# Hybrid decoder step with experts: all four expert planes added on VectorE, tail scaling and rounding reordered, prefetch kept for block 20

**Profiler page.** The page is one execution under the profiler, slowest core; times in us unless marked ns, Lnnn a source line. Parts: engine busy times, 40 slices in busy tenths (PEclk is TensorE's granted clock), DMA queues, the critical chain, the costliest instruction groups (busy, mean ns, idle before and its releaser), DMA issues.

```text
span 1555.0 us, 38382 instructions
## 1 busy us (share of the span) xinstructions
PE 1498.0 (96%) x16304; PEld 853.0 (55%) x16304; DVE 730.9 (47%) x1619; ACT 242.8 (16%) x443; POOL 104.0 (7%) x136
## 2 busy tenths in 40 slices
PE   8999999999999999999999999999999999999397
PEld 8999999998443334433344334433344333343196
DVE  5357333344445335453354434453344543455474
ACT  5433322232100000000000000000000000001244
POOL 1000000000000000100000000000000000000140
PEclk9999999999999999999999999999999999999699
DMA  7411922353989999999999999999999999999551
GB/s 253 161 55 55 312 83 82 139 196 123 378 330 400 407 409 409 410 396 408 408 410 405 399 406 409 408 391 403 402 403 403 394 401 403 404 401 365 204 183 45
DMA packets 83467, 491.93 MB, mean 316 GB/s; under 512 B 13950, under 2 KB 19174, under 8 KB 30052
## 3 DMA queue, kind: packets, MB, share of 16 engines
q1 hardware_dynamic: 76260, 473.51, 77.7%
q0 software_dynamic: 7056, 17.56, 3.3%
q10 hardware_dynamic: 96, 0.07, 0.0%
HBM read 478.45 MB, written 29.79 MB: 327 GB/s over the span
## 4 chain that ended last, share of the span: by engine, by line
PE 73%; DMA 12%; SPq 5%; DVE 5%; ACT 2%; issue 2%; POOL 0%; POOLq 0%; DVEq 0%; ACTq 0%
PE ps L2257 34%; PE ps L2267 17%; PE ps L1908 9%; DMA raw<-w_up 8%; PE ps L2098 3%; SPq L609 3%; DMA raw<-w_ple_chunks 2%; PE ps L1848 2%; PE ps L1849 2%; PE ps L1850 2%; PE ps L2254 1%; SPq L597 1%; DVE hq L1727 1%; PE ps L1972 1%; ACT S L831 1%
## 5 line engine op out<-in xcount | busy, mean ns | idle before, releaser
L2257 PE MATMUL ps<-raw,xT 128*32 128x512 f32 x6072 | 663.9, 594 | 6.3 <-DMA raw<-w_up 6.3
L2257 PEld LDWEIGHTS ps<-raw,xT 128*32 128x32 f32 x6072 | 191.7, 110 | 461.5 <-issue 417.4
L2267 PE MATMUL ps<-raw,acT 128*32 128x256 f32 x6144 | 338.0, 379 | 2.9 <-DMA raw<-w_down_rows 2.9
L2267 PEld LDWEIGHTS ps<-raw,acT 128*32 128x32 f32 x6144 | 199.7, 110 | 148.5 <-issue 18.6
L1621 DVE TENSOR_SCALAR gl<-ps 128x256 f32<-128x256 f32 x96 | 34.8, 418 | 456.3 <-ACT gl L1004 456.3
L1654 DVE STREAM_TRANSPOSE acT<-arow 32x192 f32<-32x192 f32 x512 | 189.1, 369 | 7.4
L1645 DVE STREAM_TRANSPOSE xT<-xg 32x256 f32<-32x256 f32 x372 | 161.7, 435 | 15.3 <-DMA xg<-m_rows,ius 9.7
L1004 ACT ACTIVATE gl<-ps 128x256 f32<-128x256 f32 x96 | 29.9, 385 | 668.9 <-PE ps L2257 668.9
L1908 PE MATMUL ps<-aTh,wh 128*128 128x272 f32 x512 | 107.3, 291 | 1.5 <-DVE qTl L1312 1.0
L1908 PE MATMUL ps<-aTh,wl 128*128 128x272 f32 x512 | 106.0, 288 | 0.0
L1908 PE MATMUL ps<-aTl,wh 128*128 128x272 f32 x512 | 105.6, 288 | 0.0
(11 more groups left out here) (385 smaller groups left out, 1306.5 us busy)
## 6 DMA issues: line engine op xcount, KB each, us to landing
raw<-w_up SPq DMA_DIRECT2D x253, 1024.0 KB
raw<-w_down_rows SPq DMA_DIRECT2D x128, 1024.0 KB
raw<-w_mix SPq DMA_DIRECT2D x25, 1024.0 KB
y_rows<-c_zero SPq DMA_DIRECT2D x4, 2176.0 KB, 21.4
yk<-y_rows SPq DMA_DIRECT2D x8, 1024.0 KB, 8.3
raw<-w_ple_chunks SPq DMA_DIRECT2D x4, 1024.0 KB, 7.8
ahead<-w_up SPq DMA_DIRECT2D x3, 1024.0 KB, 15.5
xin<-x_prompt SPq DMA_DIRECT2D x4, 512.0 KB, 6.7
```

What stands on the lines that cost most here:

```text
L2257: ins = mmul(ps[32 * j:32 * j + 32, b, :], xT[:, k, 32 * g:32 * g + 32], w[:, 512 * q:512 * q + 512], start=False, stop=(k == UPC - 1))
L2267: ins = mmul(ps[32 * j:32 * j + 32, bank + b, 0:LB], a, raw[slot][:, D * (k % 2) + LB * q:D * (k % 2) + LB * q + LB], start=(k == 0), stop ...
```

**Old kernel.**

| what | value |
|---|---|
| median of 3 runs (range) | 1551.65 us (1550.14 to 1553.39) |
| profiled execution: own time, span | 1556.83 us, 1555.0 us |
| granted TensorE clock, mean | 0.987 of full speed |
| busy: PE, DVE, ACT, POOL | 96%, 47%, 16%, 7% |
| data moved | 491.93 MB, 316 GB/s mean |
| chain that ended last: PE, DMA, SP queue, DVE, ACT | 73%, 12%, 5%, 5%, 2% |
| idle of the up matmuls (L2257) that ended with a weight DMA | 6.3 us |
| idle of the down matmuls (L2267) that ended with a weight DMA | 2.9 us |

**Computes.**

```python
def _moe(x, w_router, b_router, w_up, b_up, w_down, b_down):
    logits = x @ w_router + b_router
    top_v, top_i = lax.top_k(logits, TOP_K)            # 4 of 32
    gate = jax.nn.softmax(top_v, axis=-1)
    ...                                                 # rows sorted by expert, in blocks
    def expert_block(args):
        xb, e = args
        h = (xb @ w_up[e] + b_up[e]).reshape(MOE_BLOCK, D_FF, 2)
        x_glu = jnp.minimum(h[..., 0], SWIGLU_LIMIT)
        x_lin = jnp.clip(h[..., 1], -SWIGLU_LIMIT, SWIGLU_LIMIT)
        act = x_glu * jax.nn.sigmoid(SWIGLU_ALPHA * x_glu) * (x_lin + 1)
        return act @ w_down[e] + b_down[e]
    ...
    return jnp.einsum('tk,tkd->td', gate, y)            # four planes, added

def _ple(h, p, g, w_gate, w_proj):
    gate = jax.nn.sigmoid(_rmsnorm(h, g) @ w_gate)
    return h + gate * (p @ w_proj)

# per layer: h += mixer(rmsnorm(h)); h += moe(rmsnorm(h)); h = ple(h, p); at the end rmsnorm(h, g_final)
```

**Patch.** VectorE adds the four planes of every tile itself, and GpSimd adds none. In the tail, ScalarE scales the rows of block nb-2 and evicts `gT3` ahead of rounding gate chunks 2 and 3, and rounds chunk 4 behind the last block's rows; VectorE scales its part of the rows of block nb-2 ahead of split 2, adds tile 0 behind `yl`, and makes split 4 behind the first tile's `n_low`. The stash `ahead` holds the first three up chunks of block 20 instead of block 1, so that block 1 reads all its chunks from the ring, and block 20's refill of `raw[0]` to `raw[2]` is left out. The load of the first gate chunk, which shares memory with the stash, moves from behind block 2 to behind block 21. Two gains are read from rows laid out in DRAM instead of by a broadcast. SyncE waits for eight adds instead of six ahead of tile 3's reads.

```diff
--- before.py
+++ after.py
@@ -67,6 +67,7 @@
 UPC, DNC = 8, 4
 BLK = UPC + DNC
 PEEL = 3
+STASH = 20
 MAXOVER = (T * TOPK - NEXP) // CAP
 NB = NEXP + MAXOVER
 ROWS_DUMP = T + P
@@ -581,7 +582,7 @@
             sp.wait_ge(b_rnd, 2)
             sp.wait_ge(tab_done, 1)
             for l in range(3):
-                sp.dma_start(ahead[l][:], w_up[1, l]).then_inc(ahead_in, 16)
+                sp.dma_start(ahead[l][:], w_up[STASH, l]).then_inc(ahead_in, 16)
 
             def expert_of(i):
 
@@ -597,11 +598,11 @@
                     sp.dma_start(bup[4 * j:4 * j + 4].bitcast(F32),
                                  bs_dram[bass.ds(e_cur, 1), j, 0:2 * FF].rearrange("e (q n) -> (e q) n", n=512)).then_inc(bup_in, 16)
                 for l in range(UPC if first else BLK):
-                    if not first and isinstance(i, int) and i == 2 and l < 3:
+                    if not first and isinstance(i, int) and i == STASH and l < 3:
                         continue
                     sp.wait_ge(tiles_done, TB + l + 1 if first else TB + 12 * i - 16 + l + 1)
                     if first:
-                        src = w_up[2, l] if l < 3 else w_up[1, l]
+                        src = w_up[1, l]
                     elif l < UPC:
                         src = w_up[bass.ds(e_cur, 1), l].rearrange("e p n -> (e p) n")
                     else:
@@ -610,10 +611,14 @@
 
             body(1, True)
             body(2, False)
-            sp.dma_start(gate_r[0][:], A["w_ple_chunks"][1]).then_inc(ple_in, 16)
             end = sp.value_load(tabN[0:1, 0:1], min_val=NEXP, max_val=NEXP + MAXOVER)
             nb = sp.value_load(tabN[0:1, 1:2], min_val=NEXP - PEEL, max_val=NEXP + MAXOVER - PEEL) + PEEL
-            with sp.Fori(PEEL, end) as i:
+            with sp.Fori(PEEL, STASH) as i:
+                body(i, False)
+            body(STASH, False)
+            body(STASH + 1, False)
+            sp.dma_start(gate_r[0][:], A["w_ple_chunks"][1]).then_inc(ple_in, 16)
+            with sp.Fori(STASH + 2, end) as i:
                 body(i, False)
             e_prev = sp.value_load(tabE[0:1, bass.ds(nb - 1, 1)], min_val=0, max_val=NEXP - 1)
 
@@ -621,7 +626,7 @@
             sp.wait_ge(xh_done, nb)
             for g in range(3):
                 sp.dma_start(bd3[NEXP * g:NEXP * g + NEXP].bitcast(F32), bs_dram[:, g % 2, 2 * FF:]).then_inc(bd_in, 16)
-            sp.dma_start(gple[:], A["g_ple"].broadcast_to([P, D])).then_inc(gf_in, 16)
+            sp.dma_start(gple[:], A["g_ple_rows"]).then_inc(gf_in, 16)
             for l in range(DNC):
                 sp.wait_ge(tiles_done, TB + 12 * nb - 16 + l + 1)
                 sp.dma_start(raw[l][:], w_dn[bass.ds(e_prev, 1), l].rearrange("e p n -> (e p) n")).then_inc(landed[l], 16)
@@ -645,14 +650,14 @@
             tile_rows(1)
             g_final = A["g_final"].rearrange("(a d) -> a d", a=1)
             sp.wait_ge(gsum_done, 1)
-            sp.dma_start(gfin[:], g_final.broadcast_to([P, D])).then_inc(gf4_in, 16)
+            sp.dma_start(gfin[:], A["g_final_rows"]).then_inc(gf4_in, 16)
             sp.wait_ge(y_add, 4)
             tile_rows(2)
             for j in range(4):
                 cols = slice(QD * j, QD * j + QD)
                 sp.dma_start(gpl4[TS * j:TS * j + TS], A["g_ple"][:, cols].broadcast_to([TS, QD])).then_inc(gf4_in, 16)
                 sp.dma_start(gfi4[TS * j:TS * j + TS], g_final[:, cols].broadcast_to([TS, QD])).then_inc(gf4_in, 16)
-            sp.wait_ge(y_add, 6)
+            sp.wait_ge(y_add, 8)
             tile_rows(3)
             sp.wait_ge(gs_lo, 1)
             for j in range(4):
@@ -736,12 +741,6 @@
             pool.wait_ge(scattered, 16 * nb - 32)
             scatter(nb - 2)
             pool.wait_ge(scattered, 16 * nb - 16)
-            for i in range(1, NT):
-                y = yk[i % 2] if i < NT - 1 else yk4
-                pool.wait_ge(x_in[i], 64 if i < NT - 1 else 144)
-                for k in (0, 2):
-                    nc.gpsimd.tensor_tensor(y[:, k, :], y[:, k, :], y[:, k + 1, :], ALU.add).then_inc(pair_sum, 1)
-
 
         @block.scalar
         def _(act):
@@ -1055,20 +1054,20 @@
             nc.scalar.activation(gate1[:], gcol[:, bass.ds(nb - 1, 1)], ACT.Copy)
             nc.scalar.activation(gate3[CAP:P], gside[CAP:P, :, bass.ds(nb - 1, 1)].rearrange("p s b -> p (s b)"), ACT.Copy).then_inc(pick_in, 1)
             silu(nb - 1, TB + 12 * nb - 8)
-            round_ple(2)
-            round_ple(3)
             act.wait_ge(scattered, 16 * nb - 32)
             y_copy(nb - 2, TB + 12 * nb - 4)
             act.wait_ge(pick_in, 1)
             act.wait_ge(gs_tr, 1)
             nc.scalar.activation(gT3[:], slot2(3)[0:3 * NEXP, 0:T], ACT.Copy).then_inc(gs_ev, 1)
-            round_ple(4)
+            round_ple(2)
+            round_ple(3)
             act.wait_ge(tiles_done, TB + 12 * nb)
             nc.scalar.activation(yh[0:CAP, 0:2 * LB].rearrange("p (b n) -> p b n", b=2), ps[0:CAP, 0:2, 0:LB], ACT.Copy,
                                  scale=gate1[0:CAP, 0:1]).then_inc(yh_done, 1)
             nc.scalar.activation(yh[0:CAP, 2 * LB:3 * LB], ps[0:CAP, 2, 0:LB], ACT.Copy, scale=gate1[0:CAP, 0:1]).then_inc(yh_done, 1)
             act.wait_ge(yn_done, 1)
             nc.scalar.activation(yh[0:CAP, 3 * LB:], yn[0:CAP], ACT.Copy).then_inc(yh_done, 1)
+            round_ple(4)
 
             def in_square(i):
 
@@ -1704,30 +1703,28 @@
             linear(nb - 1)
             swiglu(nb - 1)
             turn_act(acT2, nb - 1)
-            split_ple(2)
             dve.wait_ge(scattered, 16 * nb - 32)
             side_rows(nb - 2, TB + 12 * nb - 4)
+            split_ple(2)
             split_ple(3)
-            split_ple(4)
             added = [0]
 
             def add_rows(i):
 
                 w = WF[i]
                 y = yk[i % 2] if i < NT - 1 else yk4
-                for k in range(0, TOPK, 1 if i == 0 else 2):
-                    if i:
-                        dve.wait_ge(pair_sum, 2 * (i - 1) + k // 2 + 1)
+                for k in range(TOPK):
+                    if i and k == 0:
+                        dve.wait_ge(x_in[i], 64 if i < NT - 1 else 144)
                     elif k == 0:
                         dve.wait_ge(x_in[0], 48)
-                    elif k == 2:
+                    elif i == 0 and k == 2:
                         dve.wait_ge(y_in, 16)
                     if k:
                         dve.wait_ge(y_add, added[0])
                     nc.vector.tensor_tensor(hq[i][:], hq[i][:], y[:, k, 0:w], ALU.add).then_inc(y_add, 1)
                     added[0] += 1
 
-            add_rows(0)
             dve.wait_ge(tiles_done, TB + 12 * nb)
             for g in range(SETS):
                 ins = nc.vector.tensor_scalar(yn[32 * g:32 * g + 32, :], ps[CAP:P, g, 0:LB], gate3[CAP:P, g:g + 1], None, ALU.mult)
@@ -1743,11 +1740,12 @@
                                            in1=yh[0:CAP, 2 * LB:3 * LB].bitcast(F32), op0=ALU.mult, op1=ALU.subtract).then_inc(yl_done, 1)
             dve.wait_ge(yh_done, 3)
             nc.vector.tensor_tensor(yl[0:CAP, 3 * LB:], yn[0:CAP], yh[0:CAP, 3 * LB:].bitcast(F32), ALU.subtract).then_inc(yl_done, 1)
+            add_rows(0)
 
             def h_rows(i):
 
                 w = WF[i]
-                dve.wait_ge(y_add, 2 * i + 4)
+                dve.wait_ge(y_add, 4 * i + 4)
                 if i == 0:
                     for hf in range(2):
                         cols = slice(512 * hf, 512 * hf + 512)
@@ -1788,6 +1786,7 @@
             dve.wait_ge(gf_in, 16)
             h_rows(0)
             n_low(0)
+            split_ple(4)
             add_rows(1)
             h_rows(1)
             in_rinv(0)
@@ -2311,19 +2310,18 @@
             pe.wait_ge(ent_done, 1)
             slot_rows(range(NT))
 
-            def body(i, first):
+            def body(i, first, late=False):
+                stash = isinstance(i, int) and i == STASH
                 for l in range(UPC):
-                    if not first:
-                        pe.wait_ge(landed[l], 16 * (used[l] - lead[l]) + 16 * i + 16)
-                    elif l < 3:
+                    if stash and l < 3:
                         pe.wait_ge(ahead_in, 48)
                     else:
-                        pe.wait_ge(landed[l], 16 * used[l] + 32)
+                        pe.wait_ge(landed[l], 16 * (used[l] - (lead[l] if late else 0)) + 16 * i + 16)
                     if l == 0:
                         pe.wait_ge(bup_in, 32 * i + 32)
                         pe.wait_ge(lin_done, SETS * i)
                         pe.wait_ge(xh_done, i + 1)
-                    up_chunk(l, xT1 if first else xT, ahead[l] if first and l < 3 else raw[l])
+                    up_chunk(l, xT1 if first else xT, ahead[l] if stash and l < 3 else raw[l])
                 pe.wait_ge(ah_done, i)
                 if first:
                     pe.wait_ge(row_step, 11)
@@ -2338,8 +2336,11 @@
             body(2, False)
```

(7 more changed lines are left out.)

**Predicted.** Bounds: late-saturated weight DMA with a lull in block 1, and a tail where TensorE waits behind late scaling, scatter and adds. Sum: 1551.65 - 5 - 14.5 + 3 - 1 = about 1534 us, range 1526 to 1544.

**After the run.** New time over old: 0.9913, so faster.

| what | before | after |
|---|---|---|
| median (range) | 1551.62 us (1550.14 to 1553.39, 4 runs) | 1538.65 us (1536.73 to 1538.84, 4 runs) |
| ratio, 95% interval | | 0.9913 [0.9896, 0.9930], that is 10.9 to 16.1 us less |
| profiled execution: own time, span | 1556.83, 1555.0 us | 1538.78, 1537.0 us |

The kernel became 13.0 us faster.

What follows compares the result with a forecast made beforehand.

Steps and rivals of the forecast that it cites:

- The stash: Block 1: keeping the prefetched chunks for block 20 frees ring buffers at once, ending a 5.3 us DMA idle; about 5 us back.
- the last scatter: Tail: scaling the rows of block nb-2 before rounding gate chunks comes about 14 us earlier, ahead of scatter and read-back.
- 14.5 us: Tail, scaling first and later adds together: some 14 us behind the last expert matmul instead of about 28; 14 to 15 gained.
- The adds behind `yl`: Tail: TensorE waits 18.8 us for `yl` behind tile 0's adds; the change puts these adds after it.
- the cost in the gate stage: Gate stage: two more 1.27 us VectorE adds in tiles 1 to 3, a 2.3 us split in tile 0; 3 us charged.
- GpSimd's silence: Gate stage: GpSimd's adds no longer overlap VectorE, worth perhaps 1 us.

**Why the prediction was right on the whole, and where it missed.**

The change took the kernel from 1551.62 to 1538.65 us; forecast were 1534 us, with 1526 to 1544 as the range.

**Main cause: the last scatter starts ahead of the last expert matmul's end instead of behind it.** Before, ScalarE and VectorE waited in program order for a gate chunk (landing at 1448.8 us) before they scaled rows of block nb-2 that had been ready for over 10 us (TensorE had finished them at 1436.7 us); scatter, read-back and the adds of tile 0 followed, and TensorE stood 18.8 us. With only the scaling (and the eviction of `gT3`) put ahead of the rounding, the kernel took 1546.47 us instead of 1552.12 (5.0 to 9.0 us less): the largest single part of the 13.0 us. All changes of the tail together, with the old stash, took it to 1543.56 us (7.8 to 13.5 us less). In the traces the way from the last expert matmul to the first gate matmul shrinks from 33.0 to 24.1 us with the scaling alone, and to 18.5 us with the adds of tile 0 put behind `yl` as well. These 14.5 us are the size that was forecast for the two together; the time got less, as the gate stage behind them grew (below).

**The adds behind `yl` gave little by themselves.** The prediction named TensorE's wait for `yl` (the rest part of the last block's rows), which stood behind the adds of tile 0. With the adds put behind `yl` but the scatter left late, that wait fell from 18.8 to 6.2 us and the time only to 1551.21 us (0.5 to 4.0 us less): a wait of 8.1 us came up for `xnb` (the tile that is transposed for the gate matmuls), which needs the same adds. A wait belongs to the last thing that it needs, here the read-back. On top of the early scatter the same order is worth some 4 us, worked out from medians (the change with GpSimd's adds kept took 14.2 us less, the stash alone 3.5, the scaling alone 5.7, which leaves 5.0; by the ratios 4.3); no run measured that by itself, and the intervals of the kernels are as wide as that.

**The stash: mechanism borne out, size right within what could be measured.** Five us were forecast for keeping the three prefetched chunks for block 20, from the DMA's idle in block 1. The idle is gone with the new stash (shares of 1.00 and more) and comes back with the old one (4.1 us in that trace). With the stash alone moved the kernel took 3.5 us less (0.9 to 5.6); between the whole tail with the old stash and the whole change lie 4.9 us by the medians, 2.9 by the ratios. In the traces the block stage, from the first up matmul of block 0 to the last expert matmul, takes 1037.6 to 1038.1 us in the three kernels with the new stash and 1042.0 to 1044.8 in the four with the old. Part of that can be another thing that came with it: TensorE's stall for a weight chunk in block 0, 1.5 to 2.1 us with the old stash, is 0.7 us or less with the new, and no run tells the two apart. The bytes are the same in both; what differs is whether a ring buffer that isn't freed leaves the DMA with nothing to fetch (block 1) or only shortens a queue (block 20).

**The step that failed is the cost in the gate stage.** Three us were charged for the adds and split 4 on VectorE, and one us taken off for GpSimd's silence, net 2; from the first gate matmul to the end the trace went from 72.6 to 76.4 us, 3.8. The size is rough: with only the stash moved, and so the same tail as before, this stretch took 71.1 us, and with the whole new tail and the old stash 77.8. Two things in the traces lengthen it. First, TensorE waits once, for tile 3, behind the four adds (TensorE's timeline of the changed kernel):

```profile
1498.90 1.17 PE L2399 MATMUL ps<-ident,xnb 128*128 128x128 f32 x8 [2.55 <-DVE xnb L1765]
```

Second, the clock, which the prediction left out. TensorE's windows of the changed kernel at the start of the gate stage and behind that wait, and then the same start in the kernel before (columns: us, busy PE, PEld, DVE, ACT, POOL, granted clock, DMA share, GB/s):

```profile
1460.00:1462.00 2.00, 1.76 (x9) 1.47 (x8) 1.43 (x3) 1.63 (x3) 0.00 (x0) 0.50 1.03 406
1462.00:1464.00 2.00, 2.00 (x11) 2.00 (x11) 2.00 (x2) 1.58 (x2) 0.00 (x0) 0.50 1.03 420
1464.00:1466.00 2.00, 2.00 (x13) 2.00 (x13) 1.97 (x2) 0.00 (x0) 0.00 (x0) 0.59 0.80 209
...
1500.00:1505.00 5.00, 5.00 (x35) 3.25 (x35) 3.80 (x6) 4.36 (x9) 0.00 (x0) 0.50 0.02 3
```

```profile
1482.00:1484.00 2.00, 1.85 (x16) 1.64 (x15) 1.33 (x3) 1.67 (x4) 1.81 (x1) 1.00 1.03 420
1484.00:1486.00 2.00, 2.00 (x19) 2.00 (x18) 1.90 (x2) 1.54 (x2) 0.00 (x0) 1.00 0.94 269
1486.00:1488.00 2.00, 2.00 (x19) 2.00 (x18) 1.93 (x3) 0.48 (x1) 1.65 (x1) 1.00 0.38 49
```

Before, the clock was 0.50 in TensorE's wait of 18.8 us too, but then the matmuls of `yl` led into the gate stage with a gap of 0.7 us, and it began at the full clock (1.00, 2.4 GHz): 16 + 19 + 19 = 54 matmuls in the first three windows. Now the adds stand between them, TensorE is idle for 3.1 us just ahead (its wait for `xnb`, the last of three waits of 3 to 4 us; the clock is 0.51 in the mean from 1445 to 1460 us), and the stage begins at 0.50 (1.2 GHz), with 9 + 11 + 13 = 33 matmuls in the same time. The 21 that are missing take 2.2 us at 19 in 2 us. The wait for tile 3 is followed by 0.50 again. The Trainium skill ("TensorE: Matmul & The Clock Gate", Part 1) says that the array's clock is set by how busy it has been recently; the trace agrees, with 0.50 behind either idle stretch. Against both stands a wait for the sum of squares of tile 4, which was 1.9 us before and is 0.2 us after. In the kernel before it was followed by a fall of the clock as well, which the changed kernel doesn't have there:

```profile
1525.00:1530.00 5.00, 3.48 (x28) 3.46 (x29) 2.74 (x6) 3.06 (x5) 0.00 (x0) 0.80 0.24 90
1530.00:1535.00 5.00, 5.00 (x39) 5.00 (x39) 1.21 (x2) 0.55 (x2) 0.00 (x0) 0.86 0.02 3
```

The terms that can be counted, 2.5 + 2.2 - 1.7 = 3.0 us, are most of the 3.8; what the second slow stretch of the changed kernel cost, less that of the kernel before, was not measured. In VectorE's own time, by its rows below, the six more adds cost 3.3 us, and split 4 takes 2.28 us; of this TensorE saw only the one wait of 2.55 us.

**What is left of the gap is not settled.** The time lies 4.7 us above the 1534 that was forecast. The gate stage, at 3.8 us (71.1 to 77.8 at the widest, 6.7) instead of 2, is 2 to 5 of them. The stash can be another: 1534 was worked out from the median of before, 1551.65 us, but the idle was read from an execution of 1556.83 us, which had 5.8 us of it between 435 and 450 us where three other traces with the old stash had 4.1 to 5.0.

**Taking GpSimd's adds away has no effect that shows in the time.** With them put back into the changed kernel it took 1537.90 us, not told apart from 1538.65. That fits the rows of VectorE by form in the gate stage of the kernel before (operations, shapes, busy us and mean ns):

```profile
L1727 DVE TENSOR_TENSOR hq<-hq,yk 128x1024 f32<-128x1024 f32 x6 | 9.5, 1577 | 0.3
L1767 DVE TENSOR_TENSOR xnb<-hq,gple 128x1024 f32<-128x1024 f32 x3 | 5.6, 1873 | 0.1
L1762 DVE TENSOR_TENSOR hq<-ps,hq 128x1024 f32<-128x1024 f32 x3 | 3.7, 1225 | 0.1
```

and of the changed kernel:

```profile
L1725 DVE TENSOR_TENSOR hq<-hq,yk 128x1024 f32<-128x1024 f32 x12 | 14.7, 1224 | 0.3
L1765 DVE TENSOR_TENSOR xnb<-hq,gple 128x1024 f32<-128x1024 f32 x3 | 3.7, 1225 | 0.1
```

Six more adds cost VectorE 14.7 + 3.7 - 9.5 - 5.6 = 3.3 us and not 7.3, since the operations that read two tiles of SBUF lost 1577 - 1224 = 353 and 1873 - 1225 = 648 ns each beside GpSimd, while the add that reads PSUM took 1225 ns with and without. The Trainium skill ("SBUF — State Buffer", Who interferes with whom) states that a VectorE instruction with two SBUF inputs contends with a GpSimd instruction that reads SBUF; the trace agrees, with those three means.

**What to carry to other kernels.**

Where an engine's program puts a wait for a late transfer ahead of work that is ready, look at what that work releases: a short scaling ahead of a rounding freed a scatter, a read-back and the adds behind it, and in the traces that shortened the way to the next stage by 9 us, and by 15 with the adds put in a better place as well. Before taking a wait for the cause, ask what else the waiting step needs: putting the adds out of its way alone turned 18.8 us into waits of 6.2 and 8.1 us and gave at most 4 us. Look at the clock behind the gaps too: here three waits of 3 to 4 us were followed by a gate stage that began at 0.50 instead of 1.00, which cost some 2 us. Three extra buffers were worth 3 to 5 us more here where the transfer queue was full (block 20) than where their early use left the DMA with nothing to fetch (block 1).

**What was not expected of the hardware.**

In all four traces with the old stash TensorE stands 1.5 to 2.1 us in block 0 for its fourth weight chunk; of the three with the new stash, it stands 0.74 us there in one and not noticeably in two. The program up to there is the same but for which rows of the up weights the three stash loads, issued just behind that chunk, read (block 1's or block 20's). Why that matters wasn't tried, and stays open.
